# Two layers of a hybrid diffusion backbone: half of the first tile's expert routing moves from the outflow into the expert stage, the outflow's loads and order are changed, and stage ends are rearranged

## The edit

**Starts and ends.** `c_layer` for both layers and the loads of the first `load_once` are issued in `ada_stage` behind `cond`, whose queue then also holds the 8.4 MB of ada weights, and are waited for at its end; the two `load_once` blocks for `c_layer` are gone. In the attention of layer 0 layer 0's eight rows of modulation are stored earlier (behind tile 4), and of the other eight SP stores four and ScalarE four. In `chunk_stage` ScalarE loads two naturals of the first chunk and stores half of the last chunk's output. The last expert stage stores to the output itself, and the final copy is gone.

**Outflow.** The `loading` blocks are gone: SP issues `mix_w` inside the stage, between `load_y(0)` and `load_y(1)`. TensorE does `mix(0)` ahead of `turn_y(1)`, ScalarE issues `peer_wq` after `po_roots(1)`, and VectorE's order is changed. All queries and scores are computed, but only heads 0 to 3 are searched and finished there, in 21 half steps (`route_half_step`).

**Expert stage.** Heads 4 to 7 of tile 0 are routed between its own first dots (half steps at k = 0, 1, 3, 5, 7, ..., 36), their Exp at k=24; GpSimd waits for `half_slot` before gather 64. Tile 1 is routed from the queries on 8 slots later (`LATE`).

```diff
--- ada_stage: SP
                 sp.dma_start(s["cond"], cond[:]).then_inc(rows_out, 16)
+                for dst, src in once:
+                    sp.dma_start(dst, src).then_inc(once_in, 16)
                 sp.wait_ge(row_done, rounds)
...
                 sp.wait_ge(rows_out, 16 * 9)
+                sp.wait_ge(once_in, 16 * len(once))
--- attend_stage: SP, then ScalarE
+                    if later and n == ROWS_AT:
+                        sp.wait_ge(ada_kept, rounds_of(0))
+                        for g in range(4):
+                            store_rows(sp, 0, g)
...
-                    for ll in range(DEPTH):
...
+                    for g in range(2):
+                        store_rows(sp, 1, g)
...
+                if later:
+                    act.wait_ge(ada_kept, len(later))
+                    for g in range(2, 4):
+                        store_rows(act, 1, g)
--- chunk_stage: SP, then ScalarE
+                        for k in range(2 if c else 1):
+                            load_natural(sp, c, k, d)
                         sp.dma_start(col[u][:, :, d], s["gdcol"][chunk, d].rearrange("b t (w a) -> (b t) w a", w=2)).then_inc(nat_in[u], 16)
-                        for k in range(2):
...
+                    for k in range(2 if c + 1 < CHUNKS else 1):
                         for b in range(2):
...
+                            store_output(sp, c, k, b)
...
+                for d in range(2):
+                    load_natural(act, 0, 1, d)
...
+                act.wait_ge(o_ready, len(kept))
+                for b in range(2):
+                    store_output(act, CHUNKS - 1, 1, b)
--- outflow_stage: SP, TensorE, ScalarE
+                sp.dma_start(w[:], t["w_out"][l].rearrange("(k p) n -> p k n", p=P)).then_inc(w_in, 16)
                 load_y(1)
                 load_h(0)
...
                 turn_y(0)
+                mix(0)
                 turn_y(1)
-                mix(0)
                 mix(1)
...
                 po_roots(0)
+                turned_y(0)
+                po_roots(1)
                 act.dma_start(wq[:], t["peer_wq"][l].rearrange("(k p) n -> p k n", p=P)).then_inc(wq_in, 16)
...
+                    route_exps(act, r, 0, HALF_HEADS[0], "half_gap", "half_exp", 1)
+                    z_root(2)
--- outflow_stage: VectorE
                     for n in range(first, last):
-                        route_step(v, link, r, 0, n)
+                        route_half_step(v, link, r, 0, n, r["q"]["half_slot"])
 
                 po_first(0)
+                po_last(0)
                 po_first(1)
-                po_last(0)
...
+                po_first(3)
                 post_first(1)
-                po_first(3)
+                po_last(3)
                 post_last(1)
-                route_steps(0, 4)
-                po_last(3)
-                route_steps(4, 16)
-                left = -(-9 // (NT - 2))
-                for j in range(2, NT):
...
-                route_steps(26, ROUTE_STEPS)
+                route_steps(0, 8)
+                if NT > 4:
+                    po_first(4)
+                    route_steps(8, 10)
+                    po_last(4)
+                    route_steps(10, 12)
+                    po_first(5)
+                    route_steps(12, 14)
+                    po_last(5)
+                    post_first(2)
+                    route_steps(14, 15)
+                    post_last(2)
+                    route_steps(15, 20)
+                else:
+                    route_steps(8, 14)
...
+                for j in range(3, NT):
+                    post_first(j)
+                    if j == 3:
+                        route_steps(20, 21)
+                    post_last(j)
--- the routing by heads
+HALF_HEADS = (slice(0, PH // 2), slice(PH // 2, PH))
+HALF_STEPS = 21
...
+    q, hs = r["q"], HALF_HEADS[part]
+    if n < 8:
+        if "s_all" not in r:
+            v.wait_ge(q["s_ready"], 2 * part + n // 4 + 1)
+        route_search(v, link, r, 8 * part + n)
+    elif n == 8:
+        route_pair(v, link, r, hs)
+    elif n < 13:
+        route_best(v, link, r, hs.start + n - 9)
+    elif n == 13:
+        route_gaps(v, link, r, hs, q["half_gap"])
+    elif n < 20:
+        route_extract(v, link, r, hs, n - 14)
+    else:
+        route_finish(v, link, r, 0, hs, slot_ready, q["half_exp"], 1)
...
+HALF_AT = {9 * n // 5: n for n in range(HALF_STEPS)}
+HALF_EXPS_AT = 9 * 13 // 5 + 1
+LATE = 8
--- peer_stage: GpSimd, SP, ScalarE, VectorE
+                    if n == SLOTS // 2:
+                        pool.wait_ge(half_slot, 1)
...
+                    sp.dma_start(s["h"][tiles[p]] if l + 1 < DEPTH else out[first:first + P, :], z[:]).then_inc(stored, 16)
...
+                    if p == 0 and k == HALF_EXPS_AT:
+                        route_exps(act, r, 0, HALF_HEADS[1], "half_gap", "half_exp", 1)
...
+                        if late(p, k) in SEARCH_AT:
+                            route_step(v, link, r, p + 1, SEARCH_AT[late(p, k)])
+                    if p == 0 and k in HALF_AT:
+                        route_half_step(v, link, r, 1, HALF_AT[k], half_slot)
--- build
-            load_once(nc, [(layer[:], t["k_layer"][l])])
+            consts["layer"] = layer[:, l, :]
...
-                    with loading(nc, "w_out_ahead", [(w[:], t["w_out"][l].rearrange("(k p) n -> p k n", p=P))]) as w_in:
-                        outflow_stage(nc, l, t, s, b, w, w_in, wq, consts)
-                peer_stage(nc, l, t, s, b, wq, consts)
-        load_once(nc, [(out, s["h"][CTX_TILES:TILES].rearrange("i p n -> (i p) n"))])
+                    outflow_stage(nc, l, t, s, b, w, wq, consts)
+                peer_stage(nc, l, t, s, b, wq, consts, out)
```

More of the change, by code:

```diff
@@ L398, in attend_stage, with store_rows @@
             bias_in = (bias0_in, bias1_in)
+            rounds_of = lambda ll: len([m for m in later if m[0] == ll])
+            def store_rows(eng, ll, g):
+                first, a0 = len([m for m in later if m[0] < ll]), [a for n, a in later if n == ll][0]
+                for k in range(2):
+                    eng.dma_start(ada_columns(s["mods"][ll][k:k + 1, :])[:, g, a0:], arow[32 * g + k:32 * g + k + 1, first:first + rounds_of(ll)]).then_inc(ada_gone, 16)
             @block.sync
@@ L2121, in route_keep_scores, with route_exps @@
     act.activation(b["sc"][:, 4 * g:4 * g + 4, :].rearrange("p k n -> p (k n)"), r["ps"][:, banks[g % len(banks)]], ACT.Copy).then_inc(q["s_ready"], 1)
-def route_exps(act, r, p):
-    b, q, n = r["b"], r["q"], p - r["first"]
-    act.wait_ge(q["gap_ready"], n + 1)
-    act.activation(b["ex"][:], b["best"][:], ACT.Exp).then_inc(q["exp_ready"], 1)
+def route_exps(act, r, p, heads=slice(0, PH), ready="gap_ready", done="exp_ready", n=None):
+    b, q = r["b"], r["q"]
+    act.wait_ge(q[ready], p - r["first"] + 1 if n is None else n)
+    act.activation(b["ex"][:, heads], b["best"][:, heads], ACT.Exp).then_inc(q[done], 1)
 def route_norm_first(v, link, r, p):
@@ L2149, in route_norm_last, with route_search, route_pair @@
     v.sem_inc(q["mod_free"], 1)
+def route_search(v, link, r, hp):
+    b = r["b"]
+    top16(v, link, b["sc"][:, hp, :], b["sc2"][:, 0:PK], b["top"][:, hp, :], b["topi"][:, hp, :])
+def route_pair(v, link, r, hs):
+    b = r["b"]
+    nh = hs.stop - hs.start
+    halves = b["top"][:].rearrange("p (h two) k -> p h two k", two=2)[:, hs]
+    link(v.tensor_tensor(b["cand"][:, hs], halves[:, :, 0].unsqueeze(3).to_broadcast([P, nh, TOPK, TOPK]),
+                         halves[:, :, 1].unsqueeze(2).to_broadcast([P, nh, TOPK, TOPK]), ALU.add))
@@ new lines, in route_extract @@
+def route_extract(v, link, r, hs, n):
+    b, x, step = r["b"], n // 3, n % 3
+    nh = hs.stop - hs.start
+    cand, posf = b["cand"], b["posf"]
+    eq = cand[:, hs].rearrange("p h k n -> p (h k) n")
+    flat = lambda z: z.rearrange("p h k -> p (h k)")
+    if step == 0:
+        link(v.tensor_tensor(eq, flat(posf[:, x, hs]).unsqueeze(2).to_broadcast([P, nh * TOPK, TOPK]),
+                             b["iota"][:].unsqueeze(1).to_broadcast([P, nh * TOPK, TOPK]), ALU.is_equal))
+    elif step == 1:
+        halves = b["topf"][:].rearrange("p (h two) k -> p h two k", two=2)[:, hs, x]
+        link(v.tensor_tensor(cand[:, hs], cand[:, hs], halves.unsqueeze(2).to_broadcast([P, nh, TOPK, TOPK]), ALU.mult))
+    else:
+        link(v.tensor_reduce(flat((b["i0"], b["i1"])[x][:, hs]), eq, X, ALU.add))
@@ new lines, in route_finish @@
+def route_finish(v, link, r, p, hs, slot_ready, exp_ready, n):
+    b = r["b"]
+    i0, i1, ex, r8 = [b[x] for x in ("i0", "i1", "ex", "r8")]
+    cols = slice(hs.start * TOPK, hs.stop * TOPK)
+    link(v.scalar_tensor_tensor(i0[:, hs], i0[:, hs], float(PK), i1[:, hs], ALU.mult, ALU.add))
+    link(v.tensor_scalar(i0[:, hs], i0[:, hs], r["consts"]["layer"][:, 2:3], None, ALU.add))
+    link(v.tensor_copy(b["slot"][p % 3][:, cols], i0[:, hs].rearrange("p h k -> p (h k)")))
+    v.sem_inc(slot_ready, 1)
+    v.wait_ge(exp_ready, n)
```

(20 more changed lines are left out.)

170 lines of the change are left out of this document (66 added, 104 removed).

## The program it belongs to

```python
# h = LN(alpha * h + gate1 * concat(A,B,C,D) @ W_out) * g + b
# h = LN(alpha * h + gate2 * PEER(LN(h) * (1 + scale2) + shift2)) * g + b
```

## Baseline

| | |
|---|---|
| median of 3 executions | 5816.05 us (5814.73 to 5834.99) |
| profiled execution, own time | 5846.74 us |
| its span | 5845.0 us |
| mean granted TensorE clock | 0.941 |
| TensorE, VectorE, ScalarE, GpSimd busy | 4716.3, 3512.4, 1961.8, 1739.2 us |
| outflow of layer 0: first issue to the first gather | 1110.69 to 1352.21 us |
| outflow of layer 1: the same | 4327.81 to 4511.69 us |
| last issue of the final copy to the span's end | 5835.90 to 5845.0 us |

### Profiler output for the unedited kernel

One profiled execution on the slowest core, in us unless ns is written; L12 is line 12 of the kernel. 1 busy time (PEld: TensorE's weight loads), 2 busy tenths in 40 slices (PEclk: granted clock), 3 DMA queues, 4 the chain that ended last, 5 costly groups with the idle time before them and its releaser, 6 DMA issues. The chain is left out here.

```text
span 5845.0 us, 93482 instructions
## 1 busy us (share of the span) xinstructions
PE 4716.3 (81%) x35878; PEld 2660.9 (46%) x35878; DVE 3512.4 (60%) x7569; ACT 1961.8 (34%) x5439; POOL 1739.2 (30%) x1775
## 2 busy tenths in 40 slices
PE   5997799666879797888877698788975978888776
PEld 3455499543434252433322255468963434334222
DVE  2675444375767767686764457544437676767644
ACT  1333333202333343434333223333320334333333
POOL 0120032103444444444443202002210444444432
PEclk9997799888999999999999899869987999999999
DMA  7766322417999999999999887302241999999998
GB/s 250 265 212 232 145 78 67 161 51 318 421 421 421 420 415 422 412 420 420 418 421 421 325 276 245 105 14 85 64 158 74 421 421 421 418 421 417 420 422 335
DMA packets 385986, 1731.91 MB, mean 296 GB/s; under 512 B 86136, under 2 KB 158376, under 8 KB 217384
## 3 DMA queue, kind: packets, MB, share of 16 engines
q0 software_dynamic: 195840, 1384.89, 57.7%
q1 hardware_dynamic: 159624, 257.07, 12.9%
q10 hardware_dynamic: 30080, 83.96, 3.8%
HBM read 1642.85 MB, written 88.75 MB: 296 GB/s over the span
## 5 line engine op out<-in xcount | busy, mean ns | idle before, releaser
L2293 PE MATMUL pe_ps<-pe_ring,pe_diag 128*128 128x512 f32 x5120 | 2449.6, 612 | 652.1 <-ACT pe_diag L2326 645.4
L2355 DVE SCALAR_TENSOR_TENSOR pe_ring<-pe_ring,ro_tb 128x1024 f32<-128x1024 f32 x1280 | 1564.5, 1225 | 1023.4 <-DMA pe_ring<-in_peer_uv,ro_slot 1005.5
L2011 POOL DMA_INDIRECT pe_ring<-in_peer_uv,ro_slot x1280 | 1415.8, 1106 | 2337.4 <-PE pe_ps L2293 1778.7
L2293 PEld LDWEIGHTS pe_ps<-pe_ring,pe_diag 128*128 128x128 f32 x5120 | 893.5, 190 | 2098.9 <-ACT pe_diag L2326 1394.2
L2320 ACT ACTIVATE pe_wts<-pe_raw 128x1 f32<-128x1 f32 x1280 | 258.7, 202 | 1779.0 <-DVE pe_ring L2355 1778.1
L907 PE MATMUL pp_ps<-pp_win,pp_uT 128*128 128x439 f32 (+6 forms) x1728 | 597.4, 504 | 10.9 <-issue 8.6
L2326 ACT ACTIVATE pe_diag<-c_ident,pe_wts 128x128 f32<-128x128 f32 x1280 | 513.9, 401 | 41.9
L907 PEld LDWEIGHTS pp_ps<-pp_win,pp_uT 128*128 128x128 f32 x1728 | 326.6, 195 | 267.0 <-issue 175.3
L2322 ACT ACTIVATE pe_wts<-pe_wts,ro_gates 128x1 f32<-128x1 f32 x1280 | 376.5, 294 | 41.6
L1338 POOL TENSOR_TENSOR ch_m<-ch_at,ch_joins 128x256 f32<-128x256 f32 x288 | 204.0, 748 | 473.8 <-DVE ch_at L1632 473.8
L2069 PEld LDWEIGHTS pe_ps<-ro_tbT,peer_wq 128*128 128x128 f32 x2048 | 248.8, 192 | 61.2 <-issue 61.2
(11 more groups left out here) (357 smaller groups left out, 5279.9 us busy)
## 6 DMA issues: line engine op xcount, KB each, us to landing
...
```

The source lines that it names most:

```text
L2011: return pool.indirect_dma_start(dst, None, table, bass.IndirectOffsetOnAxis(ap=index, axis=0))
L2293: mm = pe.matmul(ps[:, y_bank(p) + c, :], diag[:, n % DIAGS, :], ring[:, n % RING, D + c * 512:D + (c + 1) * 512], start=(k == 0), stop=(k ...
L2355: v.scalar_tensor_tensor(row, row, 1.0, tb[p % 2][:], ALU.mult, ALU.mult, accum_out=raw[p % 2][:, k:k + 1]).then_inc(dots_done, 1)
```

## Timing with the edit

The edit saved 1.6% of the run time.

The changed kernel takes 5727.26 us (median of 4, 5718.22 to 5736.96) against 5816.87 us (median of 4) before: 89.6 us less by the two medians (their quotient is 0.9846). The ratio of the fast executions is 0.9836, 95% interval 0.9816 to 0.9856, which is 84 to 107 us less. The forecast was 5716 with 5674 to 5765. The profiled execution took 5718.22 us with a span of 5715.5.

The account below looks back on a forecast made before the run. Full DMA was taken to bound the expert stages, mostly VectorE the outflows. Terms 19.1 + 7.6 + 7.0 + 1.7 + 43.4 + 20.4 + 8.8 - 8 = 100.0 us off 5816.05 gave 5716, range 5674 to 5765.

Parts of the forecast that it names:

- Start, 19.1: Kernel start and `c_layer` blocks: `cond` 16.5 earlier, two blocks of 2.3 gone, less 2 for late loads: 19.1 us won.
- rival D: Start doesn't get shorter, first loads late behind the weights, modulation rows only displace others: 16.5 + 7.6 lost, 5740; chance 0.055.
- Attention, 7.6: End of the attention: 12 of 16 issues, at 0.63 us each, leave it: 7.6 us won.
- chunk stages with the block of `mix_w`, 8.7: Chunk stages: 4 of 8 issues at the end and 2 at the start gone, twice, 7.0; `mix_w` block gone twice, 1.7.
- Outflow of layer 0, 43.4: Layer 0's outflow: first gather 198.1 us after the stage's first load against 241.5: 43.4 us won.
- I keep 54.7: Front of both outflows: tile 2's load still ready 54.7 us after the stage's first load, so nothing won there.
- Outflow of layer 1, 20.4: Layer 1's outflow: gather at 163.5 us after the stage's first load against 183.9: 20.4 us won.
- Expert stage, -8: Expert stages: half routing and the Exp's table loads between gathers cost 4 us per layer, 8 in all.
- Rival A: Outflow fronts won too: tile 2's load there at t = 39, queries 16 us earlier in both layers, 5684; chance 0.15.
- Rival B: Half routing not free between gathers: 13 us a layer, 5734, chance 0.13; VectorE's 33 us in full, 5774, chance 0.06.
- more than 140 us: Sign against the prediction: GpSimd's busy time in tile 0 of the expert stage above 140 us.
- Rival C: VectorE can't keep the ring full in tile 0; with slots 2 us longer, kernel 40 us slower, 5856; chance 0.015.

Follow-up runs that it names:

- c1: The kernel before, unchanged, profiled a second time: 5807.5 us.
- e2: The kernel before plus only the outflow and half-routing changes, starts and ends as before: 5758.23 us, ratio 0.9914.
- e9: e5 with `mix_w` issued by ScalarE first in the outflow, in its own queue: 5680.46 us, ratio 0.9754 to before.
- e5: Changed kernel with `peer_wq` issued behind tile 2's load (e3) and the third and fourth query groups later: 5671.63 us, ratio 0.9748 to before.
- e6: Changed kernel with heads 4 to 7 of tile 0 also routed in the outflow, none in the expert stage: 5791.77 us, ratio 0.9961 to before.
- e3: Changed kernel with `peer_wq` issued by SP behind tile 2's load, keys and iota, ahead of tile 3's load: 5678.33 us, ratio 0.9761 to before.
- e7: Changed kernel with tile 0's 21 half steps one a slot, at slots 0 to 20: 5753.32 us, ratio 0.9858 to before.
- c2: The changed kernel again, no edit, six further executions: median 5721.03 us, ratio 0.9861 to before.

## Review

### Why the prediction was right

It was right in direction and size: 100.0 us forecast, 90 measured, inside the range, by the mechanism that had the largest chance. That the sum came so near is partly luck: the two outflows were forecast 6.5 us too high and the expert stages 4 to 6 us too low, and these errors cancel. By its own steps:

- **Start, 19.1:** 17.4 at the start and 2.3 for the second `c_layer` block, 19.7. The first loads are not late behind the weights: rival D did not happen.
- **Attention, 7.6, and chunk stages with the block of `mix_w`, 8.7:** the issues are gone as counted (10.35 to 2.77, 5.05 to 2.46 us). The chunk stages are 6.7 and 8.8 us shorter between the first two profiles, 5.5 and 2.6 between the repeats, and no single pair of profiles can tell the attention from its scatter. The means over all profiles can: the three with the old ends (before, c1, e2) have 273.0 us in the attention of layer 0 and 388.3 and 380.6 in the chunk stages, the eleven with the new ones 265.1, 383.9 and 375.1. That is 7.9 us for the attention and 9.9 for the chunk stages.
- **Outflow of layer 0, 43.4:** 39.6. The step that was off is "I keep 54.7": tile 2's load was ready at 57.8, 3.1 later. The delay is there before the two loads share: tile 1's load was ready at t = 25.7 in place of 22, and `peer_wq` was issued at 29.5 in place of 26. The bytes and their sharing went as I had it, but DMA stands nearly still at t = 6 to 9, since `mix_w`, which kept it full before, is now issued behind tile 0's loads: in its first 12 us the stage moved 2.3 MB in place of 4.4, 5 us of full DMA. How much of the 3.1 this is stays open, since e9, which closes the hole, has tile 2 only 1 us earlier than e5 and moves other waits too. The rest is the end of the stage: 6.6 us from VectorE's end to the first gather in place of 5.7. The 18 us at `po_first(4)` and VectorE's 67.5 us behind it (68.0) came as worked out.
- **Outflow of layer 1, 20.4:** 17.7. Tile 2's load was ready at t = 56.6, `mix(2)` at 135.4 in place of 133.6, and the end of the stage took 6.1 us in place of 5.7.
- **Final copy, 8.8:** 8.8.
- **Expert stage, -8:** tile 0 is 1.0 and 0.6 us longer than before, and e6 gives 2.3 and 1.9. It is the term that was mis-sized most: 1.6 to 4.2 for both layers. I had charged 2.8 us for the Exp's table loads on top of VectorE's steps; whatever both cost, all of it together is the 0.6 to 2.3 of tile 0.

Rival A (the front is won too) did not happen in the changed kernel, and e3 shows its time was to be had: 38 us by stage in both outflows, against the 32 I gave it. Rival B, a price of 13 us or more a layer, is refuted by tile 0's length and by e6. GpSimd is busy 152.9 us in tile 0 (the sum of the first two windows above). By the prediction's own words more than 140 us there would make it wrong, so one of its signs did come, but the sign was badly set: tile 0 routes tile 1 as well, and in the kernel before it already had 147.65 us, as the row below shows. Tile 0 is no more than 1.0 longer for it.

```profile
1352.20:1670.10 317.90, 259.35 (x781) 120.03 (x782) 217.00 (x465) 120.31 (x383) 147.65 (x129) 0.97 1.01 419
```

Rival C needs VectorE's load above the slot's time; with the steps every 1.8 slots it stays just below (56.77 of 60 us at its densest), and e7 shows what crossing it costs.

By stage the changed kernel wins about 100 us, by the medians 90. The lowest executions of c2's batch are 100 apart (5806.85 and 5706.68), and the single executions of the changed kernel scatter more (5706.68 to 5765.06, mean clock 0.953 to 0.942) than those of the kernel before beside them (5806.85 to 5819.41, 0.948 to 0.944). So the clock goes with the gap; why it differs more in the changed kernel was not settled.
